# Rows of an expert block laid out in another order across the partitions

**Trace summary.** The page is one execution under the profiler, slowest core; times in us unless marked ns, Lnnn a source line. Parts: engine busy times, 40 slices in busy tenths (PEclk is TensorE's granted clock), DMA queues, the critical chain, the costliest instruction groups (busy, mean ns, idle before and its releaser), DMA issues.

```text
span 1724.4 us, 21683 instructions
## 1 busy us (share of the span) xinstructions
PE 1548.5 (90%) x8536; PEld 791.9 (46%) x8536; DVE 622.3 (36%) x1314; ACT 373.6 (22%) x766; POOL 214.3 (12%) x233
## 2 busy tenths in 40 slices
PE   5999999999999899999887787899999998888786
PEld 3434344455544455545344343445555544344343
DVE  2534347888732315312111111758522211111112
ACT  2311147988510100000000000228110000000000
POOL 2010002222110011011001012111001011001001
PEclk9999999999999999999999999999999999999999
DMA  9587767933489699999999999842699999999995
GB/s 374 222 327 275 275 220 203 331 129 132 144 282 287 245 379 424 427 426 425 427 427 426 427 427 415 333 174 58 232 359 425 416 425 427 425 427 426 425 426 230
DMA packets 144656, 572.67 MB, mean 332 GB/s; under 512 B 22939, under 2 KB 79787, under 8 KB 113728
## 3 DMA queue, kind: packets, MB, share of 16 engines
q1 hardware_dynamic: 123888, 524.98, 76.4%
q0 software_dynamic: 14640, 26.03, 4.2%
q10 hardware_dynamic: 6048, 20.58, 3.6%
HBM read 543.01 MB, written 49.25 MB: 343 GB/s over the span
## 4 chain that ended last, share of the span: by engine, by line
PE 57%; DMA 34%; DVE 6%; issue 2%; ACT 1%; SPq 0%; POOL 0%; ACTq 0%; DVEq 0%; POOLq 0%
DMA mem<-in_moe_w_down_dram 19%; PE bank L2066 13%; DMA mem<-in_moe_w_gate_dram 12%; PE bank L640 9%; PE bank L2081 7%; PE bank L1007 6%; PE bank L952 4%; PE bank L2530 3%; PE bank L376 2%; PE bank L2640 2%; DMA mem<-in_mod_w_dram 1%; PE bank L974 1%; PE bank L985 1%; PE bank L2052 1%; DVE mem L1183 1%
## 5 line engine op out<-in xcount | busy, mean ns | idle before, releaser
L2066 PE MATMUL bank<-mem 128*64 128x256 f32 x4096 | 497.1, 394 | 68.7 <-DMA mem<-in_moe_w_gate_dram 40.5
L2066 PEld LDWEIGHTS bank<-mem 128*64 128x64 f32 x4096 | 284.4, 136 | 279.0 <-DMA mem<-in_moe_w_gate_dram 64.2
L2081 PE MATMUL bank<-mem 128*64 128x512 f32 x1040 | 241.8, 608 | 45.4 <-DMA mem<-in_moe_w_down_dram 41.5
L640 PE MATMUL bank<-mem 128*128 128x512 f32 x384 | 171.2, 598 | 1.3 <-DMA mem<-in_ssd_w_in_dram 1.3
L2263 ACT ACTIVATE mem<-bank 128x256 f32<-128x256 f32 x65 | 25.0, 384 | 669.9 <-PE bank L2066 663.5
L2003 POOL DMA_INDIRECT ys_dram<-mem x61 | 61.2, 1004 | 747.9 <-DVE mem L2345 713.6
L2081 PEld LDWEIGHTS bank<-mem 128*64 128x64 f32 x1040 | 71.9, 139 | 176.1 <-issue 121.4
L2345 DVE TENSOR_TENSOR mem<-bank,mem 128x512 f32<-128x512 f32 x65 | 45.0, 692 | 227.9 <-PE bank L2081 174.4
L2324 DVE TENSOR_TENSOR mem<-mem,bank 128x256 f32<-128x256 f32 x65 | 27.4, 421 | 266.6 <-PE bank L2066 156.9
L952 PE MATMUL bank<-mem 128*128 128x512 f32 x256 | 116.5, 598 | 0.0
L640 PEld LDWEIGHTS bank<-mem 128*128 128x128 f32 x384 | 70.8, 190 | 98.0 <-issue 95.8
(11 more groups left out here) (357 smaller groups left out, 1519.4 us busy)
## 6 DMA issues: line engine op xcount, KB each, us to landing
mem<-in_moe_w_up_dram SPq DMA_DIRECT2D x61, 2048.0 KB, 25.4
mem<-in_moe_w_gate_dram SPq DMA_DIRECT2D x61, 2048.0 KB, 25.7
mem<-in_moe_w_down_dram SPq DMA_DIRECT2D x60, 2048.0 KB, 26.6
mem<-in_mod_w_dram SPq DMA_DIRECT2D x24, 2048.0 KB, 8.5
ys_dram<-consts SPq DMA_DIRECT2D x55, 512.0 KB, 7.8
mem<-in_ssd_w_in_dram SPq DMA_DIRECT2D x10, 2048.0 KB, 9.2
mem<-ac_dram ACTq DMA_DIRECT2D x32, 512.0 KB, 4.3
mem<-in_ssd_w_out_dram SPq DMA_DIRECT2D x4, 2048.0 KB, 8.0
```

The source lines that it names most:

```text
L640: mm = nc.tensor.matmul(psum[c % 2][:, :], lhsT=w[:, k, (c % 4) * P:(c % 4 + 1) * P], rhs=aT[0][:, k, :], start=(k == 0), stop=(k == KD - 1))
L2066: mm = nc.tensor.matmul(bank[half * BR:(half + 1) * BR, 0:HF], lhsT=x[:, k], rhs=w[k][:, half::2], start=(k == 0), stop=(k == KD - 1), ski ...
L2081: mm = nc.tensor.matmul(bank[half * BR:(half + 1) * BR, :], lhsT=ht[:, k // 2, k % 2 * BR:(k % 2 + 1) * BR], rhs=w[:, k, half * COLS:(half ...
```

**Old kernel.**

| what | value |
|---|---|
| time, median of 3 runs | 1723.33 us (1717.82 to 1727.31) |
| span of the profiled execution | 1724.4 us |
| TensorE busy | 1548.5 us, 90% |
| VectorE busy | 622.3 us, 36% |
| chain that ended last, by engine | PE 57%, DMA 34%, DVE 6% |
| chain, DMA of the down weights | 19% |
| chain, DMA of the gate weights | 12% |
| SyncE's queue (weights), share of 16 DMA engines | 524.98 MB, 76.4% |
| GpSimd's queue (indirect DMAs among others) | 26.03 MB, 4.2% |
| indirect writes of expert outputs | 61, median 8.1 us from issue to landing |
| indirect reads of token rows | 32, median 12.3 us to landing |

**Task.**

```python
def hier_moe(h, w_group, b_group, w_router, b_router, w_gate, w_up, w_down):
    ...
    g_sel = jnp.argmax(g_logits, axis=-1)
    ...
    top_v, top_i = lax.top_k(e_logits, MOE_TOP_K)
    e_w = jax.nn.softmax(top_v, axis=-1) * g_w[:, None]
    expert_id = g_sel[:, None] * MOE_EXPERTS_PER_GROUP + top_i
    ...
    def run_block(args):
        xblk, e = args
        return (jax.nn.silu(xblk @ w_gate[e]) * (xblk @ w_up[e])) @ w_down[e]

    yb = lax.map(run_block, (xb, block_e)).reshape(cap, d)
    return jax.ops.segment_sum(yb * buf_w[:, None].astype(yb.dtype), buf_tok, num_segments=t)
```

**Patch.** A token of rank r now sits in row (r mod 8)\*8 + r div 8 of its block. A constant row that tells the rank of each row replaces the plain count wherever a row is compared with a rank; a plain count stays for lists and block numbers. The place of an output in DRAM is still by rank, so the indirect write gets its destinations from the rank of the row. The store of an overflow block, which writes without indices, is cut into 8 pieces for each half.

```diff
-C_ID, C_LE, C_GT, C_GE, C_LT, C_ONE, C_IOTA = (i * P for i in range(7))
+C_ID, C_LE, C_GT, C_GE, C_LT, C_ONE, C_RANK = (i * P for i in range(7))
...
-C_N = C_FOLD + 64
+C_IOTA = C_FOLD + 64
+C_N = C_IOTA + E + 1
+SPREAD_ROWS = 8
...
-    parts = [k == i, k <= i, k > i, k >= i, k < i, np.ones((P, P)), i]
+    upper, row = np.divmod(np.arange(P)[:, None], BR)
+    rank = row % SPREAD_ROWS * (BR // SPREAD_ROWS) + row // SPREAD_ROWS
+    ranks = np.broadcast_to((upper * BR + rank).T, (P, P))
+    parts = [k == i, k <= i, k > i, k >= i, k < i, np.ones((P, P)), ranks]
...
-    half, row = np.divmod(np.arange(P)[:, None], BR)
-    to = 2 * (np.arange(E + 1)[None] * BR + row) + half - SKIP
-    return np.concatenate([*parts, tok, e, e * BR, np.zeros((P, P)), row, to, pick.reshape(P, 8),
-                           k[:, 0:64] % 64 == i[:, 0:64]], 1).astype(np.float32)
+    to = 2 * (np.arange(E + 1)[None] * BR + rank) + upper - SKIP
+    return np.concatenate([*parts, tok, e, e * BR, np.zeros((P, P)), rank, to, pick.reshape(P, 8),
+                           k[:, 0:64] % 64 == i[:, 0:64], i[:, 0:E + 1]], 1).astype(np.float32)
...
-                    ins = V.tensor_scalar(r_Q[:, t, k], consts[:, C_IOTA:C_IOTA + BR], r_rk[:, k, t:t + 1], None,
+                    ins = V.tensor_scalar(r_Q[:, t, k], consts[:, C_RANK:C_RANK + BR], r_rk[:, k, t:t + 1], None,
                                           ALU.is_equal)
...
-                iota, at, over = consts[:, C_IOTA:C_IOTA + P], r_pos[:, :, t], r_blk[:, :, t]
+                iota, at, over = consts[:, C_RANK:C_RANK + P], r_pos[:, :, t], r_blk[:, :, t]
...
-                    V.tensor_scalar(r_oQ[:, i % 2, :], consts[:, C_IOTA:C_IOTA + P], r_pos[:, k, t:t + 1], None,
+                    V.tensor_scalar(r_oQ[:, i % 2, :], consts[:, C_RANK:C_RANK + P], r_pos[:, k, t:t + 1], None,
                                     ALU.is_equal)
...
-                            ins = nc.vector.tensor_scalar(late_D[:, k, t], consts[:, C_IOTA:C_IOTA + P], r_bk[:, k, t:t + 1],
+                            ins = nc.vector.tensor_scalar(late_D[:, k, t], consts[:, C_RANK:C_RANK + P], r_bk[:, k, t:t + 1],
                                                           r_w[:, k, t:t + 1], ALU.is_equal, ALU.mult)
...
+                ranks = dst.rearrange("(a b) d -> b a d", b=SPREAD_ROWS)
                 for half in range(2):
-                    act.dma_start(dst[:, half * COLS:(half + 1) * COLS],
-                                  yb[half * BR:(half + 1) * BR, p, :]).then_inc(done, 16)
+                    for b in range(SPREAD_ROWS):
+                        at = half * BR + b * (BR // SPREAD_ROWS)
+                        act.dma_start(ranks[b][:, half * COLS:(half + 1) * COLS],
+                                      yb[at:at + BR // SPREAD_ROWS, p, :]).then_inc(done, 16)
```

More of the change, by code:

```diff
@@ L1837, in hybrid_block @@
         OVN = 11
+        OV_STORED = 16 * 2 * SPREAD_ROWS
         moe_out = sem("moe_out")
@@ L2027, in moe_pool @@
                                             bounds_check=NT * P - 1, oob_is_err=False).then_inc(ov_xg[l], 16)
-                pool.wait_ge(ov_st[l], n_ov * 32)
+                pool.wait_ge(ov_st[l], n_ov * OV_STORED)
             pool.wait_ge(moe_xT, 2 * (PB[l] + NPAIR[l]))
@@ L2303, in moe_act @@
                     store(rows_of(P, i + (E // 2 + NB[l] - E)), 0, ov_st[l])
-                    act.wait_ge(ov_st[l], (i + 1) * 32)
+                    act.wait_ge(ov_st[l], (i + 1) * OV_STORED)
                     act.nop().then_inc(ov_step[l], 1)
```

**After the run.** New time over old: 1.0076, so slower.

The changed kernel took 1731.82 us (median of 4 runs, 1730.35 to 1738.43) against 1720.8 us before (4 runs): 11 us more at the medians. The ratio of the two sets of runs is put at 1.0076 with a 95% interval of 1.0054 to 1.0098 (the medians alone give 1.0064), so the kernel is slower, by less than 1%. The forecast was 1712 us. The profiled execution has a span of 1729.6 us. Instructions (21683), bytes (572.70 against 572.67 MB) and busy times of the engines are the same within a per cent.

A forecast was written before the change was run, and what follows sets the result against it. The prediction took DMA bytes per second to bound the second expert stage. About 8 us from its levelled tail and 3 us from the first stage made about 11 us off 1723: 1712 us, range 1697 to 1723.

The forecast's parts named there:

- What bounds the second stage: Second expert stage: bytes per second bound it; levelled engines land the last weights about 8 us sooner.
- The step that failed: Tail of the second stage: engines tied to partitions, a quarter carrying token rows and lagging; spread rows should level this.
- The first stage: First expert stage: a gain of 3 us as an estimate, 0.8 us of it from the share before its last landing.
- No gain in mid-stage: Middle of the stages: no engine seen idle, so no steady gain in the sum; more if the busy share hides waits.
- The other side: Rows dealt to engines regardless of partition, each row write delaying every engine's weights: about 1732 us; chance of slower 0.05.

**Why the prediction was wrong.**

**The main cause.** The change made the load of the DMA engines less even, not more. Token rows ride on the same 16 engines as the weights, and an engine that carries more row bytes is late with its part of every weight matrix, for which TensorE waits. Of the 64 rows of a block, four neighbouring rows and the four that lie 32 further belong to one engine, so rows 0 to 31 already reach eight engines. The change, meant to spread the ranks over more engines, puts ranks 0 to 31 on rows 0 to 3, 8 to 11, 16 to 19, 24 to 27 and the same plus 32, which is four engines of the eight that serve one half of the 128 partitions; the other four see only ranks 32 and up, and most blocks are smaller than that. Three layouts that differ in nothing but the order of rows show it: one that gives consecutive ranks to different engines by this map took 1712.5 us, 9 us less than the kernel before; one that packs eight ranks on one engine took 1752.4 us, 31 us more; one that tears neighbouring ranks 32 rows apart but leaves every rank on its engine took 1720.0 us, no different from before (ratio 0.9996, 0.998 to 1.0013). The change itself cost 11 us.

The traces show the groups of engines, too. Each transfer of weights leaves sixteen landing events, as many as there are DMA engines, and their times tell how far the engines lie apart. For the last down weights that are loaded in one piece, the sixteen events lie within 7.2 us when consecutive ranks go to different engines, and are strewn over 18.5 us in the kernel before. With the change eight of them come within 1.4 us, and the other eight 14 to 19 us after these. With eight ranks on one engine, twelve come within 1.8 us, two about 9 us after these and two about 16 us. The counts below group the engines in the same way in the second stage: with the change eight have 440 KB of rows or more and eight have none; with eight ranks on one engine two have 994 KB or more, two 700 KB or more and twelve 346 KB or less.

The sizes fit as well. Counting the tokens of each expert, 4 KB read and 4 KB written for each, gives the row bytes of each engine. A block has 2 to 64 tokens in the first stage, where one expert has 66 and the kernel gives it a second block, and 5 to 27 in the second. The time is that of the heaviest engine's excess over the mean, the sum of both stages, at 426 / 16 = 26.6 GB/s, the rate of one engine when all are taken. It is an estimate: the few blocks that no indirect DMA reads or writes are counted as if one did, and without them the three differences against before are about +11, -11 and +30 us.

| layout | excess, stage 1 | excess, stage 2 | in time | against before, counted | measured |
|---|---|---|---|---|---|
| by rank (before) | 186 KB | 256 KB | 17 us | | |
| the change | 418 KB | 322 KB | 28 us | +11 us | +11 us |
| consecutive ranks on different engines | 68 KB | 64 KB | 5 us | -12 us | -9 us |
| eight ranks on one engine | 524 KB | 742 KB | 49 us | +32 us | +31 us |

The measured differences are those of medians; by the ratios of the runs they are about +13, -7 and +34 us, so the counts hold to some 5 us. By stage, in one profiled execution each, the change cost 7.9 us in the first and 0.4 us in the second, where the counts ask for 9 and 2.5. Against the profile of the layout that leaves every rank on its engine it is 8.1 and 4.2 us, so the loss in the first stage is sure and that in the second is known only to about 4 us.

The Trainium skill has this map: the page "DMA: Bandwidth & Descriptors", section "The descriptor swizzle", gives for a transfer to 128 partitions `engine = 8 * (partition >> 6) + ((partition >> 2) & 7)`. Of the ports through which DMA reaches the partitions, the Trainium skill's page "SBUF — State Buffer", section "Door 1: The DMA port swizzle", says: 'The mapping is not "partition N → port N/8".' The runs agree with the map of engines, and show it for indirect transfers with skipped rows: neither eight neighbours to an engine nor rows dealt regardless of partition fits +11, -9, 0 and +31 us together.

**What bounds the second stage: right.** The prediction said that bytes per second bound the second expert stage, and that the engines which also carry rows delay the last weights; it read a gain of 8.2 us from the engine time idle before the last landing, while the DMA share fell through 0.50, 0.24 and 0.03. The layout that gives consecutive ranks to different engines shows it: there the share falls from 0.97 to 0.42 and then to nothing, only some 2 us are idle before the last landing, and what follows the first expert stage took 617.2 us. In the kernel before this was 624.8 us, and in the layout that leaves every rank on its engine 621.1 us, so a levelled tail is worth 4 to 8 us.

**The step that failed: which partitions share an engine.** The prediction took a share of 0.24 in the tail for a quarter of the engines, and this quarter for the first 16 of each 64 partitions, which fits if eight neighbours share an engine; then a spread by eight rows would have levelled them. But the runs show four neighbours, and the four 32 further, on one engine, so a mean block of 16 ranks reaches half of the engines before the change, four of each eight, and half after it, and blocks of 17 to 32 ranks now reach fewer than before: the spread that was to gain 11 us cost 11 us. The share fell through 0.50 to 0.24 because blocks differ in size: by the counts, the eight engines of the lower 64 partitions carry 512, 482, 410, 290, 194, 76, 20 and 0 KB of rows in the second stage, a slope and not two levels, and the landing events strewn over 18.5 us are such a slope. After the change the tail stood at 0.57 and 0.46 for ten microseconds: half of the engines, nearly even among themselves. One number, 0.24, fitted two maps, and nothing in the profile before told them apart.

**The first stage: wrong in sign.** The prediction gave it a gain of 3 us, of which 0.8 us came from the small gap before its last landing (0.84 for 5 us) and the rest from no row. With a mean of 32 rows in a block, the layout by rank reaches all engines there (326 to 698 KB of rows, by the counts), and the change took that away: half of the engines then carry about 900 KB of rows and the others about 120 KB. It cost about 8 us.

**No gain in mid-stage: right for before, but the reverse was left out.** The prediction saw no engine idle in the middle of the stages before and put no steady gain in its sum. After the change some engines do idle there: the DMA share is 0.68 from 750 to 755 us, while a weight transfer issued at 732 us was still out and SyncE, with no free buffer, issued nothing between 732.0 and 752.8 us. In the kernel before, with a pause of 16 us at the same place, it was 1.01. By this reading, which no run tests alone, the ring of weight buffers lets light engines run ahead only so far, and what they idle then is lost for good.

**The other side.** The prediction's way to a slower end had the right time, 1732 us, by luck, for its reason is wrong: rows dealt to engines regardless of partition. If that were so, no order of rows could move the time, and three orders moved it by -9, +11 and +31 us.

What stays open: all layouts moved the reads of token rows and the writes of outputs together. By the counts at 26.6 GB/s the reads alone would make about half of each difference (+6, -6 and +15 us), and so would the writes, so both seem to count; no run moved one without the other. Nor do the runs tell whether the engine follows from the partition or from the place of a row in its transfer, which are the same here, or whether a late engine is itself at its limit or something behind it.

**What to carry to other kernels.**

Where small transfers share the DMA engines with a bandwidth-bound stream, count the bytes of each engine, by the map from partition to engine, and weigh the heaviest against the mean: its excess divided by the rate of one engine came within 3 us of every median measured here (5 us by the ratios). A falling DMA share at the end of a stream says that engines are uneven, but not which; before an order of rows is chosen, find out which rows share an engine, for example with two orders that only one map tells apart.

**What the runs showed of the hardware.**

Four neighbouring partitions and the four 32 further on share a DMA engine for indirect reads and writes, as far as the runs tell: with the same bytes and instructions, the order of rows alone set the time anywhere from 1712.5 to 1752.4 us. The landing events of one weight transfer fall into the groups of engines that this map gives, eight and eight with the change, twelve, two and two with eight ranks on one engine. In the counts that fit, only the rows in use load an engine, not the skipped ones; if all rows counted alike, no order could have moved the time. An imbalance of a few hundred KB per engine, beside some 12 MB of weights that each engine moves in a stage (32 x 6 MB / 16), is enough for 0.5 to 2% of the whole program (9 to 31 us of 1721).
